# State-mixing layer: GpSimd's 32 products moved to VectorE, four head tiles in one operation, bonus sums in another place

### What does this kernel compute?

```python
r = xr @ w_rkv[0]
k = xk @ w_rkv[1]
v = xv @ w_rkv[2]
w_log = -jax.nn.softplus(-(w0 + jnp.tanh(xw @ w1) @ w2)) - 0.5
decay = jnp.exp(-jnp.exp(w_log.astype(F32)))
a = jax.nn.sigmoid(a0 + (xa @ a1) @ a2)
g = jax.nn.sigmoid(xg @ g1) @ g2
kk = hs(k * k_k).astype(F32)
kk = kk / jnp.maximum(jnp.sqrt(jnp.sum(kk * kk, axis=-1, keepdims=True)), 1e-12)
k = k * (1 + (a - 1) * k_a)
...
y, S = _wkv7_scan(S0, hs(r), hs(decay), hs(k), hs(v), -kk, kk * a_h)
...
bonus = jnp.sum(hs(r) * hs(k) * r_k, axis=-1, keepdims=True) * hs(v)
y = y + bonus.reshape(Bn, T, D)
return (y * g) @ w_out, h[:, -1], S.astype(h.dtype)
```

### What was edited?

GpSimd's loop of four products over 8 tiles goes. VectorE does the key's gain tile by tile (`gains`) and all else for four tiles in one operation (`shrunk`, `grown`); `key_decay`, one tile at a time, goes too. ScalarE's `key_gain(5)` stands one tile earlier and waits for the gain before it to be used, not for GpSimd's products. TensorE's bonus sums stand behind tiles 20 and 23, not behind tiles 18, 19, 20, 22 and 23, with other filler matmuls (`keep`).

```diff
@@ GpSimd
-                for m in range(KD):
-                    pool.wait_ge(gain_done, m + 1)
-                    pool.tensor_tensor(A[:, m, :], A[:, m, :], XX[:, m, :], ALU.mult)
-                    pool.wait_ge(kk_used, m + 1)
-                    chain(pool.tensor_tensor(K[:, m, :], K[:, m, :], sq[:, m % 2, :], ALU.mult))
-                    pool.tensor_tensor(K[:, m, :], K[:, m, :], XX[:, m, :], ALU.mult)
-                    pool.wait_ge(rkv_evac, KD + m + 1)
-                    if m == 0:
-                        pool.wait_ge(decay_done, 1)
-                    pool.tensor_tensor(R[:, m, :], R[:, m, :], HN[:, m, :], ALU.mult).then_inc(keys_done, 1)
@@ TensorE
-                bonus_at = {18: (0,), 19: (1,), 20: (2,), 22: (3, 4), 23: (5, 6, 7)}
+                bonus_at = {20: (0, 1), 23: (2, 3, 4, 5, 6, 7)}
...
-                        if m in (4, 7):
-                            keep(8 if m == 7 else 3, 2)
+                        if m == 2:
+                            keep(8, 2)
                         bonus_sums(m)
@@ ScalarE
                     if m >= 2:
-                        act.wait_ge(keys_done, m - 1)
+                        act.wait_ge(gain_used, m - 1)
...
                 key_gain(4)
+                key_gain(5)
                 tile(16)
-                key_gain(5)
                 tile(17)
@@ VectorE
-                def key_decay(m):
-                    dve.wait_ge(keys_done, m + 1)
-                    chain(dve.tensor_tensor(A[:, m, :], MX[:, m, :], A[:, m, :], ALU.mult))
-                    dve.scalar_tensor_tensor(out=chunks(MX[:, m, :], 1, 64), in0=chunks(MX[:, m, :], 1, 64), scalar=-1.0,
-                                             in1=chunks(HN[:, m, :], 0, 63), op0=ALU.mult, op1=ALU.mult)
-                    dve.tensor_scalar(chunks(MX[:, m, :], 0, 1), chunks(MX[:, m, :], 0, 1), -1.0, None, ALU.mult).then_inc(mx_done, 1)
+                def half(t, h):
+                    return t[:, 4 * h:4 * h + 4, :]
+
+                def gains(m):
+                    dve.wait_ge(gain_done, m + 1)
+                    dve.wait_ge(kk_used, m + 1)
+                    dve.tensor_tensor(K[:, m, :], K[:, m, :], sq[:, m % 2, :], ALU.mult).then_inc(gain_used, 1)
+
+                def shrunk(h):
+                    dve.wait_ge(gain_done, 4 * h + 4)
+                    dve.wait_ge(gain_used, 4 * h + 4)
+                    dve.tensor_tensor(half(K, h), half(K, h), half(XX, h), ALU.mult)
+                    chain(dve.tensor_tensor(half(A, h), half(A, h), half(XX, h), ALU.mult))
+                    dve.wait_ge(kk_used, 4 * h + 4)
+                    chain(dve.tensor_tensor(half(A, h), half(MX, h), half(A, h), ALU.mult))
+
+                def grown(h):
+                    dve.wait_ge(rkv_evac, KD + 4 * h + 4)
+                    dve.wait_ge(decay_done, 1)
+                    dve.tensor_tensor(half(R, h), half(R, h), half(HN, h), ALU.mult).then_inc(keys_done, 4)
+                    m_, d_ = (half(t, h).rearrange("p k (c n) -> p (k c) n", n=64) for t in (MX, HN))
+                    dve.scalar_tensor_tensor(out=m_[:, :, 1:64], in0=m_[:, :, 1:64], scalar=-1.0, in1=d_[:, :, 0:63], op0=ALU.mult, op1=ALU.mult)
+                    dve.tensor_scalar(m_[:, :, 0:1], m_[:, :, 0:1], -1.0, None, ALU.mult).then_inc(mx_done, 4)
...
                 def bonus_rows(m):
-                    dve.wait_ge(keys_done, m + 1)
+                    dve.wait_ge(keys_done, m // 4 * 4 + 4)
...
                 for m in range(5):
                     key_heads(m)
+                gains(0)
+                gains(1)
                 split_lo(s0 + 8)
                 for m in range(5, 8):
                     key_heads(m)
+                gains(2)
+                gains(3)
                 dve.wait_ge(decay_done, 1)
                 dve.tensor_copy(Dend[:, :, :], HN[:, :, 63:T:64])
...
-                keys_and_rows(0)
                 split_lo(s0 + 9)
-                keys_and_rows(1)
+                shrunk(0)
+                gains(4)
+                gains(5)
+                grown(0)
+                bonus_rows(0)
+                bonus_rows(1)
                 split_lo(s0 + 10)
+                gains(6)
+                gains(7)
                 bonus(0)
-                keys_and_rows(2)
                 bonus(1)
                 split_lo(s0 + 11)
-                keys_and_rows(3)
+                shrunk(1)
+                grown(1)
                 for m in range(2, KD):
-                    bonus(m)
-                    if m + 2 < KD:
-                        keys_and_rows(m + 2)
+                    bonus_rows(m)
+                    if m > 2:
+                        bonus(m - 1)
+                bonus(KD - 1)
```

More of the change, by code:

```diff
@@ L480, in build @@
             sem, "mix_done rkv_evac lora_in lora_scaled lora_mid lora_act lora_out lora_evac shift_set shift_turned shift_out".split())
-        (mx_done, lora_mix, mix_raw, mix_hi, cc_done, decay_done, kk_sq, hs_done, hs_root, hs_inv, fanned, kk_used, gain_done, keys_done, bonus_in, bonus_out) = map(
-            sem, "mx_done lora_mix mix_raw mix_hi cc_done decay_done kk_sq hs_done hs_root hs_inv fanned kk_used gain_done keys_done bonus_in bonus_out".split())
+        (mx_done, gain_used, lora_mix, mix_raw, mix_hi, cc_done, decay_done, kk_sq, hs_done, hs_root, hs_inv, fanned, kk_used, gain_done, keys_done, bonus_in, bonus_out) = map(
+            sem, "mx_done gain_used lora_mix mix_raw mix_hi cc_done decay_done kk_sq hs_done hs_root hs_inv fanned kk_used gain_done keys_done bonus_in bonus_out".split())
         (state_in, rec_begun, rec_pe, rec_act, rec_dve, kb_done, p0_done, iqt_done, y_sq, y_var, y_root, y_normed, y_parts) = map(
@@ L2725, in dve_rwkv @@
                     key_heads(m)
+                gains(2)
+                gains(3)
                 dve.wait_ge(decay_done, 1)
                 dve.tensor_copy(Dend[:, :, :], HN[:, :, 63:T:64])
[L2728 to L2732, removed]
-                keys_and_rows(0)
-                split_lo(s0 + 9)
-                keys_and_rows(1)
+                split_lo(s0 + 9)
+                shrunk(0)
[4 more added lines that the diff above has]
+                bonus_rows(1)
                 split_lo(s0 + 10)
+                gains(6)
+                gains(7)
                 bonus(0)
-                keys_and_rows(2)
                 bonus(1)
                 split_lo(s0 + 11)
-                keys_and_rows(3)
+                shrunk(1)
+                grown(1)
                 for m in range(2, KD):
-                    bonus(m)
-                    if m + 2 < KD:
-                        keys_and_rows(m + 2)
+                    bonus_rows(m)
+                    if m > 2:
+                        bonus(m - 1)
+                bonus(KD - 1)
                 def done(ins):
```

### What did one profiled run look like?

The page is one execution under the profiler, slowest core; times in us unless marked ns, Lnnn a source line. Parts: engine busy times, 40 slices in busy tenths (PEclk is TensorE's granted clock), DMA queues, the critical chain, the costliest instruction groups (busy, mean ns, idle before and its releaser), DMA issues.

```text
span 1653.2 us, 36557 instructions
## 1 busy us (share of the span) xinstructions
PE 1609.4 (97%) x13805; PEld 1537.0 (93%) x13805; DVE 1137.8 (69%) x1989; ACT 841.4 (51%) x1593; POOL 711.1 (43%) x695
## 2 busy tenths in 40 slices
PE   8989999999999999999999999999999999999998
PEld 8879999997898999999999877999999878999997
DVE  6967777537587567777755766777765796777743
ACT  5465555534653333555543474566533464655533
POOL 5644666200065211466611351466611764566500
PEclk9999999999999999999999999999999999999999
DMA  5415556453230004555455321555445513555443
GB/s 188 163 52 147 149 145 166 137 149 104 82 123 8 11 4 135 153 146 144 138 147 172 118 80 51 151 152 152 136 140 159 154 53 102 153 146 145 133 143 105
DMA packets 331820, 203.97 MB, mean 123 GB/s; under 512 B 7816, under 2 KB 327448, under 8 KB 331584
## 3 DMA queue, kind: packets, MB, share of 16 engines
q1 hardware_dynamic: 329200, 195.45, 41.0%
q0 software_dynamic: 1776, 5.60, 1.0%
q10 hardware_dynamic: 736, 1.41, 0.2%
HBM read 198.95 MB, written 3.39 MB: 122 GB/s over the span
## 4 chain that ended last, share of the span: by engine, by line
PE 79%; DVE 8%; POOL 5%; ACT 4%; issue 3%; DMA 1%; SPq 0%; DVEq 0%; POOLq 0%; ACTq 0%
PE bank L980 22%; PE bank L982 22%; PE bank L981 22%; PE bank L1438 4%; DVE lo L2349 2%; ACT hi L1785 2%; POOL lo L688 1%; PE bank L992 1%; PE bank L1366 1%; DVE SC L2566 1%; POOL qsin L708 1%; PE bank L1337 1%; PE bank L1034 1%; POOL K L766 1%; PE bank L966 1%
## 5 line engine op out<-in xcount | busy, mean ns | idle before, releaser
L980 PE MATMUL bank<-XH,hi 128*128 128x320 f32 (+1 forms) x1912 | 599.0, 313 | 2.6 <-issue 1.2
L2349 DVE TENSOR_TENSOR lo<-raw,hi 128x2048 fp32r<-128x2048 f32 (+2 forms) x193 | 408.3, 2116 | 271.1 <-ACT hi L1785 271.1
L982 PE MATMUL bank<-XH,lo 128*128 128x320 f32 (+1 forms) x1912 | 590.7, 309 | 0.0
L981 PE MATMUL bank<-XL,hi 128*128 128x320 f32 (+1 forms) x1912 | 590.7, 309 | 0.0
L1785 ACT ACTIVATE hi<-raw 128x2048 fp32r<-128x2048 f32 (+2 forms) x201 | 352.1, 1752 | 74.1 <-PE bank L982 65.4
L980 PEld LDWEIGHTS bank<-XH,hi 128*128 128x128 f32 (+1 forms) x1912 | 358.7, 188 | 12.6 <-issue 7.2
L981 PEld LDWEIGHTS bank<-XL,hi 128*128 128x128 f32 (+1 forms) x1912 | 358.8, 188 | 1.3
L982 PEld LDWEIGHTS bank<-XH,lo 128*128 128x128 f32 (+1 forms) x1912 | 358.7, 188 | 0.0
L737 POOL TENSOR_TENSOR upad<-upad,rpad 128x656 f32<-128x656 f32 x88 | 147.7, 1678 | 204.3 <-ACT upad L1906 204.3
L980 PE MATMUL bank<-GH,hi 128*128 128x320 f32 x704 | 218.6, 311 | 1.8 <-DVE lo L2349 1.8
L741 POOL COPY ust<-upad 128x4 f32 (+1 forms) x176 | 214.1, 1247 | 13.5 <-POOL upad L737 13.0
(11 more groups left out here) (396 smaller groups left out, 2317.0 us busy)
## 6 DMA issues: line engine op xcount, KB each, us to landing
raw<-in_f_w_up SPq DMA_DIRECT2D x176, 512.0 KB, 5.0
raw<-in_f_w_down SPq DMA_DIRECT2D x64, 704.0 KB, 4.7
raw<-in_b_w_rkv SPq DMA_DIRECT2D x12, 1024.0 KB, 5.1
raw<-in_a_w_in SPq DMA_DIRECT2D x11, 1024.0 KB, 5.6
raw<-in_a_w_out SPq DMA_DIRECT2D x8, 1024.0 KB, 5.2
raw<-in_b_w_out SPq DMA_DIRECT2D x4, 1024.0 KB, 6.1
raw<-in_c_w_out SPq DMA_DIRECT2D x4, 1024.0 KB, 5.2
raw<-in_a_w_in SPq DMA_DIRECT2D x6, 512.0 KB, 4.5
```

The costliest lines, as they stand in the source:

```text
L980: pe.matmul(out, a, xh(k), start=(start and k == 0), stop=False)
L981: pe.matmul(out, a, xl(k), start=False, stop=False)
L982: last = pe.matmul(out, b, xh(k), start=False, stop=(stop and k == kt - 1))
L2349: dve.tensor_tensor(lo[n % 2][:, 0:w_], raw[n % 2][:, 0:w_], hi[n % 2][:, 0:w_].bitcast(F32), ALU.subtract).then_inc(w_lo, 1)
```

### How long did it take before?

| | |
|---|---|
| Time, median of 3 runs | 1652.77 us (1652.15 to 1655.19) |
| Profiled execution: its time, its span | 1655.15 us, 1653.2 us |
| Busy: TensorE, VectorE, ScalarE, GpSimd | 97%, 69%, 51%, 43% |
| Chain that ended last, by engine | PE 79%, DVE 8%, POOL 5%, ACT 4%, issue 3% |
| GpSimd's line L766 (keys by inverse decay) in that chain | 1% |
| Mean granted TensorE clock | 0.997 of full speed |

### What was predicted before the run?

VectorE's order of work was taken to decide: the last bonus sum starts 4.3 us later and nothing behind it gives that back, which led to a forecast of 1657.0 us, between 1653.6 and 1661.0.

### What happened to the run time?

New time over old: 1.0029, so close to no change.

The changed kernel takes 1659.15 us (median of 9 runs, 1657.61 to 1662.14), the kernel before 1655.04 us in the same comparison (9 runs, 1652.15 to 1657.9). The ratio is 1.0029, with a 95% interval of 1.0021 to 1.0038: by this ratio it is slower by 4.8 us (3.5 to 6.3); the two medians alone lie 4.1 us apart. The profiled execution spans 1658.2 us, against 1653.2 us.

The account below looks back on a forecast made before the run.

Parts of the forecast that it names:

- slower by 4.3 us: State-mixing layer: last bonus sum starts near 523.1 us against 518.86 before, 4.3 us later; chance of slower 0.63.
- Wait at tile 20: TensorE reaches projection tile 20 about 496.7 us, its weights' split ends near 498.7 us: a wait of some 2 us.
- the strongest rival: VectorE finishes large products some microseconds early, tile 20 and bonus chain don't wait, near 1650.5 us; chance of faster 0.12.
- VectorE idle until the first bonus sum: VectorE idles from 499.6 to 503.0 us, since the first bonus sum comes only after projection tile 20.
- Tile 23 done at 514.4 us, 1 us earlier than before: The last split still ends in time, so projection tile 23 ends near 514.4 us, 1 us earlier than before.
- Six sums behind the last tile, 1.5 us each: Behind tile 23, after 1.9 us of fillers, VectorE paces six bonus sums at about 1.5 us per head tile.
- Nothing behind it gives that back: After the last bonus sum, no later part of the kernel recovers any of its 4.3 us delay.

### Why the forecast of "slower by 4.3 us" came out, and what it missed

The forecast said 1657.0 us from 1652.77, slower by 4.3 us; measured were 4.8 us (3.5 to 6.3), by the ratio 1.0029. The measured 1659.15 us lies above 1657.0 mostly because the kernel before, 1652.77 us as the median of 3 runs, came to 1655.04 us in 9. The direction, the size and the cause (VectorE's order of work and the late bonus sums) held; two steps, the clock and what comes back later, were wrong and partly cancelled.

**Main cause of the measured slowdown.** VectorE makes the low half of each slab of weights (the split), and TensorE's projection tiles wait for it. The changed order of VectorE puts the split for tiles 20 and 21 behind five large operations, so TensorE, which had worked through the tiles almost without a gap, waits 1.84 us there. Putting that one split ahead again brought the ratio from 1.0029 (1.0021 to 1.0038) to 1.0010 (0.9999 to 1.0021), some 3 of the 4.8 us, and the joint product of the recurrence, which waits for the last bonus sum, 3.63 us earlier; in the trace the wait is gone. The two intervals just touch, so the 3 us are rough. Made in the kernel with fillers in TensorE's waits, the same move brought 1.0031 to 1.0019, the same way, though these intervals overlap. The rest, 1.7 us by the ratio 1.0010, is not clear of zero in the times. ScalarE's part of the change was not tried alone; its half of the split for tiles 20 and 21 starts at 490.33 us, against 490.19 us before, so nothing is held up there.

**Wait at tile 20: right.** The forecast had the split end near 498.7 us and a wait of some 2 us; it ended at 496.51 + 2.28 = 498.79 us, and the wait was 1.84 us. An operation of 1280 elements was put at 1.42 us; it shows 1.49 us, as a straight line between the durations from which the forecast worked (0.49 us at 320 elements, 2.29 us at 2048) would have given, and the next starts 1.40 us later. The Trainium skill, "VectorE: DVE Perf Modes", section "The TRN2 errata — SBUF-src ops pay a fixed extra latency per instruction", gives (N + 151) / 0.96 ns for an fp32 addition of two tensors; an estimate by it for these products of 1280 elements is 1.49 us, and the trace agrees. So the strongest rival, that VectorE without GpSimd beside it would finish its large products some microseconds sooner than counted, fell; its 1650.5 us had no sum behind it.

**VectorE idle until the first bonus sum: right in kind.** Forecast was idleness from 499.6 to 503.0 us; VectorE idled until 504.74 us, because tile 20 ran its first 13 matmuls at half clock, granted 1.2 instead of 2.4 GHz (0.27 instead of 0.147 us apart, about 1.6 us in all).

**Tile 23 done at 514.4 us, 1 us earlier than before: wrong by 1.8 us.** It was done at 516.2 us. The same half clock is the reason; the forecast priced waits of TensorE as idle time alone and had no term for what they do to the granted clock.

**Six sums behind the last tile, 1.5 us each: right, but not all of it.** VectorE was to set this pace; it was 1.45 us. The last sum started at 524.76 us (523.1 forecast, 518.86 before), and the half clock stretched the last two sums and what stands behind them, the turn of the old state and the first key product: the joint product came 7.99 us later in the stage, not 4.3. With the split moved ahead and fillers put into TensorE's waits between the sums, the clock stayed full there and 2.13 us remained. With only two of the six sums put back between the tiles as well, 1.75 us remained, and VectorE shows no gap: by the trace that rest is VectorE's own unbroken work, not the number of sums in the tail, though no run with less work on VectorE tested it. That the late sums cost by themselves was shown in the kernel before: with only their place and the fillers changed it was slower by 0.74% (0.59% to 0.90%), half clock included.

**"Nothing behind it gives that back": wrong.** Of 8.13 us at the joint product 1.26 us had gone when the layer's MLP began: 0.81 us by ScalarE's split ahead of the second slab of output weights (642.67 us before, 649.99 us after), and most of the rest, 0.47 us, at the load of that slab, for which ScalarE waited 1.22 us before and 0.75 us after.

So the right total is in part luck. With the split moved ahead and fillers in the waits the joint product came 5.86 us earlier than in the changed kernel; 1.84 us of this are the wait itself, and about 4 us the half clock. Without the half clock the changed kernel's joint product would have come about 4 us later than before instead of 7.99 us, close to the forecast 4.3. So the sum was sound as far as it went, and the half clock, left out, cost more in the profiled execution than the 1.26 us that came back. The profiled execution of the kernel before has a half-clock stretch too, in layer 3, which brings the difference from 6.9 to 5.2 us, near the measured 4.8 us. In the timed runs the mean granted clock is 0.9956 for the changed kernel (9 runs), and 0.9959 (29 runs) and 0.9966 (17 runs) for the kernel before, in two other sessions. An estimate from these, 0.0003 to 0.0010 of 1658 us, is 0.5 to 1.7 us of lost clock in the mean. More exactly it stays open: fillers alone left the ratio at 1.0031 (1.0019 to 1.0043).

### What carries over to other kernels?

When work moves to an engine that also feeds the bottleneck, read that engine's order first: the small operation on which the bottleneck waits (here a split of 2.3 us) should stand ahead of the moved work, even if the engine has idle time elsewhere (4.5 us just before, 5.1 us just after). An engine that works in a fixed order and stands behind a result which the bottleneck makes late can lose more than the moved work costs: with only the place of the sums and the fillers changed the joint product came 15.25 us later, with the whole change 7.99 us. Price a wait of TensorE by its idle time and by the granted clock behind it, and judge an edit against the clock by several timed runs, not by one trace.

### What did the runs show of the hardware?

The granted clock of TensorE fell to half behind a single wait of 1.84 us in one execution and stayed full behind the same wait (1.83 us) in another. With fillers alone it was full behind the last tile (1.00 from 520 to 525 us), and a half-clock stretch of some 3 us stood at 651.5 us, where TensorE shows no gap; with fillers and the split moved ahead the clock was full in both places.

VectorE and GpSimd slowed each other. In the kernel before, the same operation on VectorE took 1.17 us while GpSimd ran its products and 0.48 us after they were done; a product with one input in PSUM (`bank`) took 0.48 us even beside GpSimd (499.53):

```profile
499.53 0.48 DVE L2716 TENSOR_TENSOR XX<-bank,VV 128x320 f32<-128x320 f32 x1
...
504.47 1.17 DVE L2701 TENSOR_TENSOR A<-AR,A 128x320 f32<-128x320 f32 x1
...
514.51 0.48 DVE L2701 TENSOR_TENSOR A<-AR,A 128x320 f32<-128x320 f32 x1
```

GpSimd's product of keys and inverse decay took 0.87 us, and 2.93 us beside VectorE's split that starts at 475.41 us:

```profile
472.00 0.87 POOL L766 TENSOR_TENSOR K<-K,XX 128x320 f32<-128x320 f32 x1
...
475.49 2.93 POOL L766 TENSOR_TENSOR K<-K,XX 128x320 f32<-128x320 f32 x1
```

The Trainium skill, "SBUF — State Buffer", section "Who interferes with whom", says that a VectorE instruction with two inputs in SBUF contends with a GpSimd instruction that reads SBUF; these rows agree.

This contention, gone with GpSimd's products, is the larger part of why VectorE's total busy time didn't grow with 32 products more. The products that it already had, with the bonus rows, took 24.0 us before and 11.1 us after, and the products that it took over 12.6 us. Of the 12.9 us saved, an estimate from the rows without GpSimd (0.48, 0.49, 0.17 and 0.55 us for each of 8 tiles, 13.5 us) puts 10.5 us to GpSimd's absence and the rest to four tiles in one operation.
